# A scan, Fourier and expert layer on eight cores: full-row products for the scan's exponents, summed decays, a tap on ScalarE, loads on another queue

## The chip, the cores and the metric

One Trainium2 chip, all 8 of its cores; each core computes one of the 8 batch items, with no exchange. The metric is the time on the device in microseconds (us) of the slowest core. The engines of a core are called PE (TensorE, matrix products), ACT (ScalarE), DVE (VectorE), POOL (GpSimd) and SP (SyncE, which here only issues transfers). PEld is PE's loading of the stationary operand.

## The reference

One layer over 4096 tokens (and 256 context tokens) of width 1024:

```
mod = silu(c) @ w_mod + b_mod                       # six vectors; the same for the context
proj = modulate(rmsnorm(x)) @ w_in                  # z, xbc, dt, f
xbc = silu(conv5(xbc) + b)                          # depthwise over tokens, five taps, 2048 channels
y_f, y_b = ssd_scan(forward), ssd_scan(backward)    # 16 heads in 4 groups, chunks of 128 tokens
  seg    = a_cs[l] - a_cs[s], -inf above the diagonal
  y_diag = (C B^T * exp(seg)) @ (x * dt);  y_off = C @ state * exp(a_cs)
  state  = state * exp(a_cs[-1]) + B^T @ (x * dt * decay_to_end)
y = rmsnorm((y_f + y_b + d_skip * xs) * silu(z))
mix = concat(y, fourier_mixer(f)) @ w_out;  x = x + g1 * mix
experts: 32 of width 512, top 2 within the best of 4 groups, rows sorted into 96 blocks of 128
  y_block = (silu(xb @ w_eg[e]) * (xb @ w_eu[e])) @ w_ed[e]
out = rmsnorm(x + g2 * experts)
```

## The kernel before

The work is written by hand for every engine, with semaphores, as eight stages parted by barriers: first stage (pre), convolution (conv), Fourier (four), scan, output product (out), routing, experts, final sum. An engine's instructions run in the order in which its program has them, and each DMA queue's transfers are issued in the order of its engine's program.

**First stage.** 34 tiles of 128 tokens: ACT takes squares (L432) and scales (L443), PE transposes (L503), DVE multiplies (L552), POOL adds (L572) into uT. After the tiles 2, 5, ..., 23 PE computes one of the w_mod blocks 4 to 11 (L457, L458); blocks 0 to 3 come ahead of tile 0 (L452). All loads stand on SP's queue: w_mod by 2 MB blocks into two buffers (load_wm, each behind the products of the block before last), x by 0.5 MB tiles into NXT = 4 buffers (load_x).

**Convolution.** 16 blocks of 128 channels by 4356 tokens. For block cc PE projects into four PSUM banks in turn (project, L655), ACT copies them out (evict, L705), DVE makes the first tap (L768, tensor_scalar) and four more taps (L771), ACT applies Silu (L739, L740), PE transposes (turn, L666) and ACT copies the transposed tiles (tok, L713). ACT's order for a block: Silu of cc, then the nine copies of block cc + 2 with the five copies of transposed tiles of cc among them.

**Scan.** A backward pass makes the states of every chunk and stores them (hb_s), and beside it the rows from which exponents are made (xx; the left sides lh by left, L1292; the right sides rh by rows, L1213). The forward pass goes through 32 chunks j of 4 groups g, with u = 4j + g. For each u:

- PE, in this order: seg(u+1), off(u), then cb(j+1) where g = 0 or state(j+2) where g = 1, then diag(u). seg makes for both directions d a product with 32 rows (L1140) and adds the mask by a product with the identity (L1142) into one of three banks. off is L1165 and L1166; diag is eight products of 64 columns (L1176), two for each head, which add the directions in PSUM.
- ACT: two exponentials into eb (L1268), the copy of diag(u-1) out (L1227), and now and then cb's copy (L1220), the state's copy (L1207) and rows (L1213).
- DVE: the product of eb, both directions, with cbf into mt (L1337), then scale_off(u) (L1326) which reads off's bank; where g = 0 the decay of the state (L1287).
- POOL, for each chunk: xdd (L1019) and the sums (L1025, L1028). It also issues transfers that cast the experts' weights to bf16 into wgu (L597), and at j = 3 the loads of w_out.

**Experts.** 96 blocks in an order that goes round four streams of blocks with NSTR = 4 weight slots. A stream's slot is loaded again only where the expert changes. PE's order for block t: gate_up(t) (L1847), turn_rows(t+1) (L1836), down(t-1) (L1866), turn_act(t) (L1856). POOL issues for each t the gathers of gate and up weights Wgu (L1788), of the block's rows hsblk (L1794, NH = 4 buffers), and of Wd for t - 1.

## Time and profile before

| | |
|---|---|
| median of 3 runs | 3061.84 us (3060.95 to 3080.14) |
| the profiled execution | 3059.78 us, span of its slowest core (core 3) 3058.2 us |
| spans of the eight cores | 2984.2 to 3058.2 us |
| PE busy | 2178.9 us (71%) |
| DVE busy | 1494.9 us (49%) |
| ACT busy | 1163.4 us (38%) |
| POOL busy | 1103.6 us (36%) |
| stages on core 3, by the timeline | first to 275, convolution to 683, Fourier to 903, scan backward to 1098, forward to 1573, output to 2030, routing to 2091, experts to 2857, final to the end |

Lines as L1337 are lines of the kernel before. A share of busy time is a mean over stages with different limits. The granted clock is PE's, as a share of 2.4 GHz: 0.50 is 1.2 GHz. In a timeline, a record's length holds the time in which a matrix product drains while the next already runs, so the distance between two starts is what a product costs in a row of them; what stands in brackets is the idle time of the engine before the instruction and what ended it.

### The profile page before, as it was taken

To read this page: it belongs to the slowest core of one execution; us is meant where nothing else is said; L and a number is where in the kernel's file an instruction comes from. 1 tells how busy PE (TensorE), PEld (TensorE's weight loads), DVE (VectorE), ACT (ScalarE), POOL (GpSimd) and SP (SyncE) were. 2 spreads that over 40 slices of the span, in tenths; PEclk is the share of its full clock that TensorE was granted. 3 is DMA by queue.
4 is the path that set the end of the run, shared out by engine and by line. 5 is a ranking of instruction groups with operands and counts; after the bars stand their busy time and mean duration, and the time that the engine had idled before them with its cause. 6 is when DMAs were issued, how large, how long until landed. Compare 5 with 4: busy or idle time off the path is not lost.

```text
span 3058.2 us, 38514 instructions; the slowest of 8 cores (2984.2 to 3058.2 us)
## 1 busy us (share of the span) xinstructions
PE 2178.9 (71%) x11650; PEld 1077.3 (35%) x11650; DVE 1494.9 (49%) x1672; ACT 1163.4 (38%) x1869; POOL 1103.6 (36%) x746
## 2 busy tenths in 40 slices
PE   6456988737974476999968999935478779989200
PEld 1224444313332332333324555522234334445100
DVE  1124899882124355777744444464123223333457
ACT  2233565521013354666636767721122122223122
POOL 1223000000015444656546777722133234444322
PEclk8778999968987755555559999966789889999655
DMA  7455488929747768786785666519999997997798
GB/s 232 157 182 123 106 167 159 177 82 150 192 122 163 192 165 159 167 171 137 155 190 169 197 197 197 176 48 241 244 256 245 242 251 183 234 265 218 247 327 355
DMA packets 237051, 583.85 MB, mean 191 GB/s; under 512 B 33452, under 2 KB 132268, under 8 KB 216376
## 3 DMA queue, kind: packets, MB, share of 16 engines
q0 software_dynamic: 65744, 245.52, 39.9%
q1 hardware_dynamic: 171112, 335.87, 33.8%
q8 instruction: 105, 1.72, 0.3%
q14 instruction: 90, 0.74, 0.1%
HBM read 796.03 MB, written 221.51 MB: 333 GB/s over the span
## 4 chain that ended last, share of the span: by engine, by line
PE 36%; DMA 28%; DVE 17%; issue 6%; ACT 5%; POOL 4%; SPq 3%; another core or an unknown queue 1%; DVEq 0%; ACTq 0%; POOLq 0%
DMA sb_hsblk<-h_s,sb_tokidx 9%; PE ps_bank L1847 8%; DVE sb_acc L771 6%; DMA out<-sb_of 5%; PE ps_bank L1866 4%; PE ps_bank L1142 3%; PE ps_bank L1140 3%; DMA hb_s<-sb_hw 3%; DVE sb_mt L1337 2%; PE ps_bank L457 2%; POOL sb_x1t L1451 2%; PE ps_bank L836 2%; PE ps_bank L655 2%; DMA sb_xt<-x 2%; PE ps_bank L838 2%
## 5 line engine op out<-in xcount | busy, mean ns | idle before, releaser
L1847 PE MATMUL ps_bank<-sb_Wgu,sb_hTx 128*128 128x512 bf16 x1536 | 352.3, 383 | 0.9 <-ACT sb_hTx L1885 0.9
L771 DVE SCALAR_TENSOR_TENSOR sb_acc<-sb_pre,sb_cpar,sb_acc 128x4356 f32<-128x4356 bf16 x64 | 304.3, 4755 | 7.1 <-DVE sb_acc L771 0.5
L655 PE MATMUL ps_bank<-sb_uT,sb_wcb 128*128 128x512 bf16 (+1 forms) x1152 | 262.8, 386 | 10.3 <-ACT sb_pre L705 7.1
L1337 DVE TENSOR_TENSOR sb_mt<-sb_eb,sb_cbf 128x1024 bf16<-128x1024 f32 x128 | 231.0, 1805 | 13.6 <-ACT sb_eb L1268 13.6
L1866 PE MATMUL ps_bank<-sb_Wd,sb_actT 128*128 128x512 bf16 x768 | 209.4, 422 | 1.4 <-DVE sb_yblk L1912 1.4
L1847 PEld LDWEIGHTS ps_bank<-sb_Wgu,sb_hTx 128*128 128x128 bf16 x1536 | 148.1, 99 | 163.6 <-issue 8.1
L1788 POOL DMA_INDIRECT sb_Wgu<-wgu,sb_widx x96 | 95.5, 994 | 284.9 <-PE ps_bank L1836 168.6
L1885 ACT COPY sb_hTx<-ps_bank 128x512 bf16<-128x512 bf16 x96 | 56.4, 587 | 365.2 <-PE ps_bank L1836 363.7
L1912 DVE TENSOR_TENSOR sb_yblk<-ps_bank,sb_g 128x512 f32<-128x512 f32 x192 | 123.7, 686 | 137.9 <-PE ps_bank L1866 136.8
L1019 POOL TENSOR_TENSOR sb_xdd<-sb_xq,sb_dts 128x1024 bf16<-128x1024 bf16 x66 | 141.9, 2160 | 126.8 <-DMA sb_bq<-tok_s 84.4
L1921 DVE TENSOR_TENSOR sb_actb<-ps_bank,sb_sgb 128x512 bf16<-128x512 f32 x96 | 66.4, 692 | 246.3 <-PE ps_bank L1847 246.3
L1268 ACT ACTIVATE sb_eb<-ps_bank 128x512 f32<-128x512 f32 x256 | 150.0, 602 | 76.1 <-PE ps_bank L1142 76.0
L1836 PE MATMUL ps_bank<-sb_ident_b,sb_hsblk 128*128 128x128 bf16 x768 | 65.8, 235 | 147.1 <-DMA sb_hsblk<-h_s,sb_tokidx 146.8
L1025 POOL TENSOR_TENSOR sb_tmp<-sb_tmp 128x1024 f32<-128x1024 f32 x32 | 101.3, 3164 | 186.6 <-ACT sb_yout L1227 173.0
L1788 POOL DMA_INDIRECT sb_Wd<-w_ed,sb_widx x96 | 95.0, 989 | 189.6 <-PE ps_bank L1866 168.4
L655 PEld LDWEIGHTS ps_bank<-sb_uT,sb_wcb 128*128 128x128 bf16 x1152 | 114.9, 102 | 129.5 <-issue 30.1
L1142 PE MATMUL ps_bank<-sb_neg,sb_ident_b 128*128 128x512 bf16 x256 | 153.2, 598 | 0.0
L1140 PE MATMUL ps_bank<-sb_rh,sb_lh 32*128 32x512 bf16 x256 | 152.0, 594 | 0.5 <-ACT sb_eb L1268 0.4
L1326 DVE TENSOR_TENSOR sb_tmp<-ps_bank,sb_ea 128x512 f32<-128x512 f32 x128 | 88.2, 689 | 121.2 <-PE ps_bank L1166 121.1
L1086 PE MATMUL ps_bank<-sb_xdd,sb_bq 128*128 128x256 bf16 x264 | 65.2, 376 | 110.9 <-DVE ps_bank L1287 85.5
L572 POOL TENSOR_TENSOR sb_uT<-sb_utmp,sb_modT 128x1024 bf16<-128x1024 f32 x34 | 64.6, 1900 | 204.2 <-DVE sb_utmp L552 204.2
L1465 PE MATMUL ps_bank<-sb_wz,sb_utb 128*128 128x512 bf16 x512 | 123.8, 398 | 16.3 <-DMA sb_utb<-ut_s 16.3
(261 smaller groups left out, 4293.8 us busy)
## 6 DMA issues: line engine op xcount, KB each, us to landing
y_sorted<-sb_yblk SPq DMA_DIRECT2D x96, 512.0 KB
sb_xt<-x SPq DMA_DIRECT2D x64, 512.0 KB, 5.7
wgu<-w_eg POOLq DMA_DIRECT2D x32, 1024.0 KB, 28.4
wgu<-w_eu POOLq DMA_DIRECT2D x32, 1024.0 KB, 12.2
sb_wm<-w_mod SPq DMA_DIRECT2D x12, 2048.0 KB
sb_tabs<-dft_tab SPq DMA_DIRECT2D x4, 4096.0 KB, 24.1
sb_xq<-tok_s SPq DMA_DIRECT2D x16, 1024.0 KB, 10.0
y_s<-sb_yout SPq DMA_DIRECT2D x32, 512.0 KB, 4.9
```

Source lines behind the costliest of these rows:

```text
L655: mm = pe.matmul(psA[g % 4][:, 0:n], lhsT=wb[:, kc, j * 128:(j + 1) * 128], rhs=uT[:, kc, tok0:tok0 + n], start=(kc == 0), stop=(kc == KC ...
L771: dve.scalar_tensor_tensor(out=ab[:, :], in0=pb[:, tap:tap + CL], scalar=cpar[:, cc, tap:tap + 1], in1=ab[:, :], op0=ALU.mult, op1=ALU.add ...
L1019: pool.tensor_tensor(out=s64(xdd[k % 3][:, :]), in0=x64(xq[L % 2], ii), in1=bcast64(dtsv(3 if d == 0 else 5)[:, ORDER[d][n], d, :]), op=AL ...
L1140: pe.matmul(SEG[v % 3][:, :], lhsT=lh[d][gp, j * 128:(j + 1) * 128], rhs=rh[(j // 4) % 2][d][gp, :, ii * 128:(ii + 1) * 128], start=True, ...
L1142: pe.matmul(SEG[v % 3][:, :], lhsT=ident_b[:, :], rhs=neg[:, d, :, :].rearrange("p r l -> p (r l)"), start=False, stop=True).then_inc(s_se ...
L1268: act.activation(out=eb[u % 2][:, d, :], in_=SEG[v % 3][:, :], func=AF.Exp).then_inc(s_exp, 1)
L1337: dve.tensor_tensor(out=mt[u % 2][:, :, :].rearrange("p d (r l) -> p (d r) l", l=128), in0=eb[u % 2][:, :, :].rearrange("p d (r l) -> p (d ...
L1465: mm = pe.matmul(PZ[nb][:, :], lhsT=utb[k % 2][:, kc, tp(t)], rhs=wz[:, kc, nb * 512:(nb + 1) * 512], start=(kc == 0), stop=(kc == KC - 1))
L1788: pool.indirect_dma_start(out=wt[t % NSTR][:, :], out_offset=None, in_=src[:, :], in_offset=bass.IndirectOffsetOnAxis(ap=widx[:, b:b + 1], ...
L1847: mm = pe.matmul(dst[:, :], lhsT=hTb[t % 2][:, kc, :], rhs=Wgu[t % NSTR][:, off + kc * 512:off + (kc + 1) * 512], start=(kc == 0), stop=(k ...
L1866: mm = pe.matmul(pd[nb][:, :], lhsT=actT[t % 2][:, fc, :], rhs=Wd[t % NSTR][:, fc * D + nb * 512:fc * D + (nb + 1) * 512], start=(fc == 0) ...
L1912: dve.tensor_tensor(out=yblk[t % NY][:, nb * 512:(nb + 1) * 512], in0=pd[nb][:, :], in1=g12[:, 1, nb * 512:(nb + 1) * 512], op=ALU.mult).t ...
```

## The change

- First stage: load_wm moves from SP's program to POOL's (blocks 0 to 5 ahead of the tiles, block b + 2 behind the addition of the tile at which block b is computed). NXT is 7. The Fourier constants csf and w4f are loaded earlier, w_in's last columns behind tile 28 instead of 25.
- Convolution: the first tap is made by ACT (first_tap) behind the ninth copy of its block; DVE makes taps 1 to 4.
- Scan: the left side for group g is a [128, 512] tile that is zero outside the group's 32 rows (left(q, k), eight for each four chunks, two sets of buffers), so seg multiplies over 128 rows. All but the first eight left sides are made in the forward pass. The two directions of eb are added by DVE ahead of the product with cbf, which then is 512 columns wide; diag has four products. DVE's order is addition, scale_off(u), product.
- Experts: NH = 8; the rows of block t + 4 are gathered behind Wgu of block t. The one-hot tiles of the routing lie at another place in SBUF.

```diff
-                NXT = 4
+                NXT = 7
...
 (SP)
-            load_wm(0)
-            load_wm(1)
+            for i in range(4):
+                load_x(i)
             sp.dma_start(out=n2row[:, :], ...)
...
-                if i % 3 == 2 and 6 + (i - 5) // 3 < 12:
-                    load_wm(6 + (i - 5) // 3)
...
 (POOL)
+            for b in range(6):
+                load_wm(b)
             pool.wait_ge(s_sc, 2)
             for i in range(NTA):
...
+                if i in BLK_AFTER and BLK_AFTER[i] + 2 < 12:
+                    load_wm(BLK_AFTER[i] + 2)
...
 (ACT, convolution)
+            def first_tap(cc):
+                act.wait_ge(s_cev, 9 * cc + 9)
+                if cc >= 2:
+                    act.wait_ge(s_silu2, 2 * (cc - 1))
+                act.activation(out=acc[cc % 2][:, :], in_=pre[cc % 2][:, 0:CL], func=AF.Copy, scale=cpar[:, cc, 0:1]).then_inc(s_tap0, 1)
...
 (DVE, convolution)
-                dve.tensor_scalar(out=ab[:, :], in0=pb[:, 0:CL], scalar1=cpar[:, cc, 0:1], scalar2=None, op0=ALU.mult).then_inc(s_tap, 1)
+                dve.wait_ge(s_tap0, cc + 1)
...
 (PE, seg)
-                    pe.matmul(SEG[v % 3][:, :], lhsT=lh[d][gp, j * 128:(j + 1) * 128], rhs=rh[(j // 4) % 2][d][gp, :, ii * 128:(ii + 1) * 128],
+                    pe.matmul(SEG[v % 3][:, :], lhsT=lhq[(j // 4) % 2][d][:, g, ii * 128:(ii + 1) * 128], rhs=rh[(j // 4) % 2][d][:, :, ii * 128:(ii + 1) * 128],
...
 (PE, diag)
-                    for d in range(2):
-                        mm = pe.matmul(YB[:, r * 64:(r + 1) * 64], lhsT=mt[u % 2][:, d, r * 128:(r + 1) * 128],
-                                       rhs=xq[...], start=(d == 0), stop=(d == 1))
+                    mm = pe.matmul(YB[:, r * 64:(r + 1) * 64], lhsT=mt[u % 2][:, r * 128:(r + 1) * 128],
+                                   rhs=xq[...], start=True, stop=True)
...
 (DVE, forward pass)
+                dve.wait_ge(s_exp, 2 * u + 2)
+                dve.tensor_tensor(out=eb[u % 2][:, 0, :], in0=eb[u % 2][:, 0, :], in1=eb[u % 2][:, 1, :], op=ALU.add).then_inc(s_es, 1)
+                scale_off(u)
                 if g == 0:
                     dve.wait_ge(s_cbf, j + 1)
                 if u >= 2:
                     dve.wait_ge(s_dg, u - 1)
-                dve.wait_ge(s_exp, 2 * u + 2)
-                dve.tensor_tensor(out=mt[u % 2][:, :, :]..., in0=eb[u % 2][:, :, :]..., in1=cbf[j % 2][...].to_broadcast([128, 8, 128]), op=ALU.mult)
-                scale_off(u)
+                dve.wait_ge(s_es, u + 1)
+                dve.tensor_tensor(out=mt[u % 2][:, :]..., in0=eb[u % 2][:, 0, :]..., in1=cbf[j % 2][...].to_broadcast([128, 4, 128]), op=ALU.mult)
                 if g == 0 and j + 2 < LAST:
                     decay(1, j + 2)
+                if u % 2 == 0 and u // 16 + 1 < 8:
+                    left(u // 16 + 1, (u % 16) // 2)
...
 (POOL, experts)
-                pool.wait_ge(s_xhm, t - NH + 1)
-                gather_rows(pool, t)
+                if t + NH - NSTR < NB:
+                    pool.wait_ge(s_xhm, t - NSTR + 1)
+                    gather_rows(pool, t + NH - NSTR)
```

## Rows read from the trace of the kernel before

**Rows 1.** Busy time by stretch: engine us (x instructions), granted clock, DMA share, GB/s.
```profile
0.00:275.00 275.00, 157.78 (x596) 73.32 (x596) 70.99 (x126) 86.64 (x139) 65.05 (x41) 0.80 0.53 176
...
1330.00:1430.00 100.00, 95.26 (x460) 40.16 (x458) 77.47 (x71) 62.91 (x120) 58.58 (x27) 0.50 0.79 171
...
2100.00:2300.00 200.00, 133.64 (x724) 65.80 (x725) 45.52 (x78) 37.13 (x62) 56.81 (x58) 0.81 0.96 233
...
2500.00:2700.00 200.00, 182.90 (x1078) 92.86 (x1077) 69.18 (x119) 52.69 (x90) 86.24 (x88) 0.95 0.88 212
```

**Rows 2.** Timeline, first stage: start us, us, engine, line, operation [idle before].
```profile
179.31 1.06 ACT L432 ACTIVATE sb_junk<-sb_xt 128x1024 f32<-128x1024 f32 x1 [8.62 <-DMA sb_xt<-x]
...
203.03 1.06 ACT L432 ACTIVATE sb_junk<-sb_xt 128x1024 f32<-128x1024 f32 x1 [6.86 <-DMA sb_xt<-x]
...
216.41 0.62 PE L503 MATMUL ps_bank<-sb_ident_b,sb_xn 128*128 128x128 bf16 x8
...
232.69 0.62 PE L503 MATMUL ps_bank<-sb_ident_b,sb_xn 128*128 128x128 bf16 x8
```

**Rows 3.** Timeline, convolution stage, one channel block.
```profile
467.97 2.48 DVE L768 TENSOR_SCALAR sb_acc<-sb_pre,sb_cpar 128x4356 f32<-128x4356 bf16 x1
...
468.62 3.69 ACT L740 ACTIVATE sb_post<-sb_acc,sb_cpar 128x4096 bf16<-128x4096 f32 x1
470.56 19.33 DVE L771 SCALAR_TENSOR_TENSOR sb_acc<-sb_pre,sb_cpar,sb_acc 128x4356 f32<-128x4356 bf16 x4
472.22 1.32 ACT L705 CAST sb_pre<-ps_bank 128x256 bf16<-128x256 f32 x3
...
486.75 0.59 ACT L705 CAST sb_pre<-ps_bank 128x512 bf16<-128x512 f32 x1 [1.14 <-PE ps_bank L655]
```

**Rows 4.** Timeline, forward pass of the scan, one chunk and the next.
```profile
1289.10 1.22 DVE L1337 TENSOR_TENSOR sb_mt<-sb_eb,sb_cbf 128x1024 bf16<-128x1024 f32 x1
...
1289.33 3.19 POOL L1025 TENSOR_TENSOR sb_tmp<-sb_tmp 128x1024 f32<-128x1024 f32 x1 [5.60 <-ACT sb_yout L1227]
...
1291.57 0.69 DVE L1326 TENSOR_TENSOR sb_tmp<-ps_bank,sb_ea 128x512 f32<-128x512 f32 x1 [1.25 <-PE ps_bank L1166]
...
1293.37 2.73 DVE L1337 TENSOR_TENSOR sb_mt<-sb_eb,sb_cbf 128x1024 bf16<-128x1024 f32 x1
...
1307.48 2.73 DVE L1337 TENSOR_TENSOR sb_mt<-sb_eb,sb_cbf 128x1024 bf16<-128x1024 f32 x1
```

**Rows 5.** Timeline of PE in the forward pass, at the full clock, then at half.
```profile
1214.59 0.39 PE L1142 MATMUL ps_bank<-sb_neg,sb_ident_b 128*128 128x512 bf16 x1
1214.82 0.27 PE L1165 MATMUL ps_bank<-sb_hw,sb_CTq 128*128 128x256 bf16 x1
...
1215.04 0.40 PE L1176 MATMUL ps_bank<-sb_xq,sb_mt 128*128 128x64 bf16 x8
1215.37 0.39 PE L1140 MATMUL ps_bank<-sb_rh,sb_lh 32*128 32x512 bf16 x1
...
1230.36 0.60 PE L1140 MATMUL ps_bank<-sb_rh,sb_lh 32*128 32x512 bf16 x1
1230.89 0.61 PE L1142 MATMUL ps_bank<-sb_neg,sb_ident_b 128*128 128x512 bf16 x1
1231.29 0.42 PE L1165 MATMUL ps_bank<-sb_hw,sb_CTq 128*128 128x256 bf16 x1
```

**Rows 6.** Busy time by stretch, forward pass, around a fall of the clock.
```profile
1223.00:1224.00 1.00, 0.00 (x0) 0.00 (x0) 1.00 (x1) 0.00 (x0) 1.00 (x1) 1.00 0.00 0
...
1227.00:1228.00 1.00, 1.00 (x4) 0.37 (x4) 1.00 (x1) 1.00 (x3) 0.43 (x1) 0.60 0.97 205
```

**Rows 7.** Waits of PE, expert stage: us in total, times, longest.
```profile
PE ps_bank L1836 <- DMA sb_hsblk<-h_s,sb_tokidx: 146.8, 27, 18.4
```

**Rows 8.** Timeline, expert stage: one wait for a block's rows.
```profile
2334.68 1.01 PE L1836 MATMUL ps_bank<-sb_ident_b,sb_hsblk 128*128 128x128 bf16 x8 [8.42 <-DMA sb_hsblk<-h_s,sb_tokidx]
...
2339.33 3.93 PE L1847 MATMUL ps_bank<-sb_Wgu,sb_hTx 128*128 128x512 bf16 x16
```

More of the change, by code:

```diff
@@ L247, in build @@
                     eb = [sb("eb%d" % i, [128, 2, 512]) for i in range(2)]
-                    mt = [sb("mt%d" % i, [128, 2, 512], BF16) for i in range(2)]
+                    mt = [sb("mt%d" % i, [128, 512], BF16) for i in range(2)]
                     cbf = [sb("cbf%d" % i, [128, 512], BF16) for i in range(2)]
@@ L311, in build @@
             same = sb("same", [128, NB])
-        NH, NY = 4, 4
+        NH, NY = 8, 4
         with region():
@@ L332, in build @@
                 iota = sb("iota", [128, 128], F16)
-                rowoh = [sb("rowoh%d" % j, [128, NT, 128], F16) for j in range(2)]
+                rowoh = [nc.alloc_sbuf_tensor_at("sb_rowoh%d" % j, [128, NT, 128], F16, offset=dts_at + 8192 * j) for j in range(2)]
                 tokoh = [sb("tokoh%d" % j, [128, NT, NB], F16) for j in range(2)]
@@ L366, in build @@
         d_const, d_n2 = sem1("d_const"), sem1("d_n2")
-        d_wm = [sem1("d_wm%d" % i) for i in range(2)]
+        d_wm = [sem("d_wm%d" % i) for i in range(2)]
         d_x = [sem1("d_x%d" % i) for i in range(NXT)]
@@ L573, in pre_pool @@
                                    in1=modT[:, 0:8, which:which + 1].to_broadcast([128, KC, 128]), op=ALU.add).then_inc(s_uT, 1)
+                if i in BLK_AFTER and BLK_AFTER[i] + 2 < 12:
+                    load_wm(BLK_AFTER[i] + 2)
             pool.wait_ge(s_uT, NTA)
+            for i in range(2):
+                pool.wait_ge(d_wm[i], 32 * 6)
         d_cpar = sem2("d_cpar")
@@ L725, in conv_act @@
                     evict(cc, tb)
+                first_tap(cc)
             for q in range(5):
@@ L1288, in decay, with left @@
                                       op=ALU.mult).then_inc(s_hm, 1)
-            def left(b):
-                dve.wait_ge(s_xx, b + 1)
-                dve.tensor_scalar(out=lh[b % 2][:, (b // 2) * 512:(b // 2 + 1) * 512], in0=xx[b % 2][:, (b // 2) * 512:(b // 2 + 1) * 512],
-                                  scalar1=sel[:, 8:9], scalar2=sel[:, 9:10], op0=ALU.mult, op1=ALU.add).then_inc(s_lh, 1)
+            def left(q, k):
+                d, g = k // 4, k % 4
+                dve.wait_ge(s_xx, 2 * q + 2)
+                if q >= 2:
+                    dve.wait_ge(s_seg, 32 * (q - 1))
+                dve.tensor_scalar(out=lhq[q % 2][d][:, g, :], in0=xx[d][:, q * 512:(q + 1) * 512],
+                                  scalar1=sel[:, 12 + g:13 + g], scalar2=sel[:, 16 + g:17 + g], op0=ALU.mult, op1=ALU.add).then_inc(s_lh, 1)
             dve.tensor_scalar(out=lnd[:, :], in0=dts[:, 0, :], scalar1=1e-30, scalar2=None, op0=ALU.max).then_inc(s_lnd, 1)
@@ L1314, in scan_dve @@
                     dve.tensor_copy(out=ea[:, :, d, :], in_=dtsv(2 if d == 0 else 4)[:, 2:NTA, d, :]).then_inc(s_w, 1)
-                if n >= 1 and x_less_mid(n - 1) is not None:
-                    left(x_less_mid(n - 1))
+                if n >= 1 and x_less_mid(n - 1) in (2, 3):
+                    for k in range(4 * x_less_mid(n - 1) - 8, 4 * x_less_mid(n - 1) - 4):
+                        left(0, k)
             dve.wait_ge(s_w, 8)
@@ L2151, in _prep_inputs @@
     sel[:, 10], sel[:, 11] = -1.0 * (jj >= 1), -1.0 * (jj == 2)
+    for g4 in range(4):
+        mine = np.arange(128) // 32 == g4
+        sel[:, 12 + g4], sel[:, 16 + g4] = (half == 1) & mine, (half == 0) & mine
     m["sel"] = sel
```

58 lines of the change are left out of this document (24 added, 34 removed).

## The prediction

> **What bounds the kernel now.** I read the page's slices first, then the chain that ended last, then the table of stretches, and last the timelines of the four stages that the change touches. No engine bounds the whole: the eight stages have limits of their own, parted by barriers, so each is costed by itself and the sum made at the end. The first stage waits for loads: DMA is busy only 0.53 of it [rows 1], ScalarE waits 8.62 us for an x tile that stands on SP's queue behind 2 MB of w_mod [rows 2]. In the convolution VectorE runs without a gap. In the forward pass of the scan TensorE is busy 95 of 100 us, at a granted clock of 0.50 [rows 1]. The expert stage begins with TensorE waiting and DMA at 0.96, and gets to TensorE at 0.91 busy later [rows 1].
>
> **First stage (w_mod to GpSimd's queue, seven x buffers).** Three tiles and one w_mod block take 23.7 us where they wait for x (179.31 to 203.03 in [rows 2]) and 16.3 us where the x tiles are there (216.41 to 232.69 in [rows 2]). After the change SP carries x alone and stays up to seven tiles ahead, so the second price should hold everywhere. Some six of the periods are starved: 6 x 7.4 = 44 us. The load it asks for is 3.5 MB in 16.3 us, 225 GB/s, and the stage's 176 GB/s at 0.53 share [rows 1] leave room. GpSimd now issues a load behind the addition for its tile and waits there for the w_mod matmuls; queued behind is the next addition, for which VectorE waits, but both stand behind the same matmuls already. At the very start x and two w_mod blocks now share DMA where w_mod went first: about 3 us later. The Fourier constants only change place on SP, with slack. Term: -41 (bounds -25 and -48).
>
> **Convolution (first tap to ScalarE).** Now one channel block is 2.48 + 19.33 us of VectorE, pitch 21.8. VectorE alone would come down to 19.4, a gain of 2.4 x 16 = 38. But the new instruction stands on ScalarE between the last copy out of PSUM and the next block's Silu. Silu: 467.97 to 472.22, 4.2 us. From the first copy to the end of the last, paced by TensorE, 472.22 to 487.3, 15.1 us. The first tap, 4356 elements at the Silu's 3.69 us for 4096, is 3.9 us [rows 3]. TensorE cannot run more than four banks ahead, so these stand in a line: 23.2 us. ScalarE's loop becomes the bound, 1.4 us longer, for some ten blocks: +13. The first two blocks start some 3 us later; the last three have no transposes and do get VectorE's 2.4 us each: -7. Term: +9. Bounds: -6 if TensorE stays at the full clock in the loop, +22 if waits for stores that are hidden now come on top.
>
> **Scan, forward pass.** One chunk (four groups) takes 14.11 us (1293.37 to 1307.48 in [rows 4]), 32 of them.
> What is taken away: a 32-row product is followed by the full one after 0.53 us, while a full one is followed by the next after 0.40 us (half clock) [rows 5]: the weight load is hidden only behind a full product. So four steps of a group save 0.13 each, and four of eight products of 64 columns another 0.28: 0.8 us of TensorE a group. The Trainium skill ("TensorE: Matmul & The Clock Gate", Why this matters for your kernels) has one 32-row matmul take as long as one of 128 rows; by that the first saving would be nothing, a group would be 0.3 to 0.5 us longer than below and the sum some 45 us higher, 3117 (counted with rival 1). The row disagrees by those 0.13 us, and the sum goes by the row.
> What is added on VectorE: the 1024-element product of 1.22 us [rows 4] becomes an addition and a product of 512, by the same rate 0.62 each, so nothing is gained there, and a left side every second group costs 0.4.
> What is moved counts most. Before, the product for group u needs only the exponents and runs while TensorE does seg(u+1) and off(u); diag(u) finds it done. After, VectorE's order is addition, scale_off(u), product, and scale_off(u) needs off(u), which stands directly ahead of diag(u) on TensorE. So TensorE idles in every group for scale_off (0.61 pitch of a 0.69 record, [rows 4]), the product (0.62) and about 0.3 of hand-overs. Only cb and the state products fit into this hole. The cycle at half clock: diag 0.3 + seg 1.7 + off 0.6 to its end + 0.1 + 0.61 + 0.62 + 0.2 = 4.1 us, 16.5 a chunk. At the full clock, by a step of 0.23 after a full product and 0.33 for eight small ones [rows 5]: 0.17 + 0.9 + 0.4 + 0.1 + 0.61 + 0.62 + 0.2 = 3.0, 12.0 a chunk.
> On top comes GpSimd. Its three large additions of a chunk (3.19 us in [rows 4]) shut out a VectorE instruction that reads two SBUF operands: 2.73 us instead of 1.22, while the scaling from PSUM keeps 0.69 [rows 4]. Now each group has two such instructions, both near the critical cycle: 3 x 1.3 = 3.9 us at the full clock, where there is least slack, and half of it at half clock, as the addition has slack there. That gives 15.9 and 18.3 us a chunk. Had GpSimd no hold, 12.0; had each operation the full 2.2 us of hold, 18.6 and more.
> The Trainium skill ("SBUF — State Buffer", SBUF: two separate sides) says the pair is an exclusive lock for VectorE instructions with two SBUF inputs; it would put the new addition under it as well. No row shows that addition.
>
> **Expert stage (rows eight ahead).** TensorE waits 27 times, 146.8 us, at the turning of a block's rows [rows 7]. The rows land behind their block's 2 MB of weights in the same queue, so the wait names rows and means weights. With rows there, TensorE turns them and does the down products of the block before while the weights still come. In [rows 8] that is the stretch from 2334.68 to 2339.33, 4.6 us. If every wait gave it back, 27 x 4.6 = 124. But DMA is at 0.96 for the first half [rows 1], and its bytes stay the same: there only 4% of some 400 us, 16 us, can go. In the rest DMA has slack, 0.88 [rows 1], and three or four bursts of loads can each give some 3 us. Term: -27 (bounds 0 and -75). Placing the one-hot tiles elsewhere costs nothing: no instruction of it changes.
>
> **Sum.** -41 + 9 + 71 - 27 = +12. Against the profiled execution, 3059.78 us (span 3058.2 and 1.6 around it), that is 3072. The median of the three runs is 2 us higher; I leave it in the rounding and predict 3072.
>
> **Rivals.** (1) Slower: the clock stays at half in the forward pass, because the new holes break up TensorE's work as fast as full rows fill it. Against: the clock did rise once even with 32-row products. 18.3 instead of 16.5 is +58: 3130. It decides for slower from 17.1 us a chunk. (2) The expert stage gives far more: waits for weights become shorter because down products free weight slots earlier, and DMA at 0.96 hides idle engines. -75 instead of -27: 3024. For: 27 waits; against: the share. (3) GpSimd's holds fall beside TensorE's work, so that a chunk costs 12 to 13 us at the full clock; the pass gives back 50 instead of costing 71: 2951. Against: the chain has a hole in each group, so any hold of the product shows. Half of it gives 3010. (4) The w_mod loads on GpSimd's queue come slower, and the first stage gains 15 only: 3098.
>
> **How the numbers follow.** The forecast and what lies within 20 us of it: 0.38. Rival 1: 0.22; rival 2: 0.13; rival 3, whole or half: 0.17; rival 4: 0.10. Within 1% (31 us), about what a measurement of this kernel can tell, is 3031 to 3092. The forecast's share lies inside it, with a little of it above: same 0.37. Faster is rivals 2 and 3: 0.29. Slower is rivals 1 and 4 and the rest of the forecast: 0.34. The range leaves out rival 3 where it holds whole, and the ends where several rivals add up: 2990 to 3142.
>
> **What would show it.** First stage: w_mod blocks every 16 us and the barrier some 41 us earlier. Convolution: VectorE idle before its first tap instruction, pitch 22 to 23 us. Forward pass: TensorE's small products waiting over 1.2 us for VectorE's product in every group, and 15 to 18 us a chunk. Experts: TensorE's waits move from the turning of rows to the gate products. The prediction is wrong if TensorE finds that product ready, or if DMA is not what holds the first half of the experts.

## The result, and the profile after

| | before | after |
|---|---|---|
| median | 3062.15 us (10 runs) | 3133.89 us (9 runs) |
| the profiled execution | 3059.78 us | 3133.09 us, span 3131.6 us (core 2) |
| spans of the eight cores | 2984.2 to 3058.2 us | 3048.6 to 3131.6 us |

The ratio is 1.0223, 95% interval 1.0188 to 1.0258: the change costs 2.2%, some 70 us, where +10 us was forecast. (Comparisons leave disturbed runs out; the medians of the table hold all.)

The stages are parted best by marks that every core has: the end of the last w_mod product, the first and the end of the last of VectorE's tap instructions, the first and the end of the last product into mt, the first gate product, the end of the last down product. Each number is the mean over the eight cores of the profiled execution:

| us | before | after | difference |
|---|---|---|---|
| start to VectorE's first tap instruction | 303.3 | 268.6 | -34.7 |
| convolution, VectorE's first to last tap instruction | 358.0 | 380.8 | +22.8 |
| to the first product of the forward pass | 429.6 | 433.3 | +3.7 |
| forward pass | 461.8 | 544.7 | +82.9 |
| to the first gate product (output, routing) | 538.2 | 532.7 | -5.5 |
| experts | 721.7 | 714.7 | -7.0 |
| final sum | 217.1 | 214.0 | -3.1 |
| mean span | 3029.6 | 3088.8 | +59.2 |

In the kernel after, ScalarE's first tap (3.9 us) stands ahead of VectorE's first tap instruction. Counted from the first tap on either engine, the head is 38.8 us shorter and the convolution 26.9 us longer.

The slowest core is 73 us behind that of before; the rest of that is the spread of the cores. So the loss is the forward pass and the convolution, and the head of the program gave back little more than a third of it. Busy time by stretch of the kernel after (engine us (x instructions) for PE, PEld, DVE, ACT, POOL; granted clock; DMA share; GB/s), the same stretches as in [rows 1]:

```profile
0.00:275.00 275.00, 189.67 (x978) 91.76 (x979) 75.72 (x132) 100.27 (x157) 93.55 (x72) 0.85 0.65 193
1330.00:1430.00 100.00, 60.31 (x279) 27.01 (x278) 78.76 (x95) 51.70 (x100) 45.99 (x23) 0.63 0.52 119
2100.00:2300.00 200.00, 122.76 (x682) 59.99 (x680) 90.21 (x236) 31.91 (x53) 65.59 (x66) 0.77 0.79 207
2500.00:2700.00 200.00, 165.40 (x937) 81.51 (x935) 59.88 (x105) 45.63 (x79) 76.75 (x79) 0.92 0.98 248
```

In the second row TensorE is busy 60 of 100 us, against 95 before: it no longer bounds the pass, and no other engine is at 90 either. That is the sign of a chain with waits in it. The first row shows the loads denser, 0.65 of DMA against 0.53.

**First stage.** The timeline of the kernel after, against [rows 2]:

```profile
163.25 9.11 PE L442 MATMUL ps_bank<-sb_wm,sb_svb 128*128 128x512 f32 x16
...
179.09 9.71 PE L442 MATMUL ps_bank<-sb_wm,sb_svb 128*128 128x512 f32 x16
188.74 1.12 PE L443 MATMUL ps_bank<-sb_bmr,sb_oner 1*128 1x512 f32 x2
189.79 0.62 PE L488 MATMUL ps_bank<-sb_ident_b,sb_xn 128*128 128x128 bf16 x8
```

A block and three tiles take 15.8 us (163.25 to 179.09), the price that was expected everywhere, and the tile after the last block is turned at 189.79 where [rows 2] has 232.69: 43 us earlier on these two cores.

**Convolution.** One channel block of the kernel after, against [rows 3]:

```profile
440.78 3.92 ACT L710 ACTIVATE sb_acc<-sb_pre,sb_cpar 128x4356 f32<-128x4356 bf16 x1
...
444.80 19.33 DVE L775 SCALAR_TENSOR_TENSOR sb_acc<-sb_pre,sb_cpar,sb_acc 128x4356 f32<-128x4356 bf16 x4 [4.53 <-ACT sb_acc L710]
445.01 3.69 ACT L746 ACTIVATE sb_post<-sb_acc,sb_cpar 128x4096 bf16<-128x4096 f32 x1
448.61 1.31 ACT L704 CAST sb_pre<-ps_bank 128x256 bf16<-128x256 f32 x3
...
463.93 0.58 ACT L704 CAST sb_pre<-ps_bank 128x512 bf16<-128x512 f32 x1 [1.14 <-PE ps_bank L653]
464.66 3.92 ACT L710 ACTIVATE sb_acc<-sb_pre,sb_cpar 128x4356 f32<-128x4356 bf16 x1
...
468.69 9.62 DVE L775 SCALAR_TENSOR_TENSOR sb_acc<-sb_pre,sb_cpar,sb_acc 128x4356 f32<-128x4356 bf16 x2 [4.55 <-ACT sb_acc L710]
```

Read ScalarE's round: first tap at 440.78, Silu to 448.6, nine copies to 464.5, the next first tap at 464.66. 23.88 us, where one block of before had 21.84, and VectorE now stands still 4.5 us in each block. VectorE waits longest for the third block, whose first tap stands behind a whole round of ScalarE. That wait in the kernel after, then in that of before:

```profile
325.95 19.33 DVE L775 SCALAR_TENSOR_TENSOR sb_acc<-sb_pre,sb_cpar,sb_acc 128x4356 f32<-128x4356 bf16 x4 [14.66 <-ACT sb_acc L710]
```
```profile
358.77 2.49 DVE L768 TENSOR_SCALAR sb_acc<-sb_pre,sb_cpar 128x4356 f32<-128x4356 bf16 x1 [3.02 <-ACT sb_post L739]
```

**Forward pass.** TensorE and VectorE of the kernel after for two groups, first at the full clock, then at half:

```profile
1345.79 0.28 PE L1178 MATMUL ps_bank<-sb_xq,sb_mt 128*128 128x64 bf16 x4 [0.80 <-DVE sb_mt L1348]
...
1346.13 0.38 PE L1143 MATMUL ps_bank<-sb_rh,sb_lhq 128*128 128x512 bf16 x1
...
1347.10 0.27 PE L1169 MATMUL ps_bank<-sb_hbr,sb_CTq 128*128 128x256 bf16 x1
...
1347.48 0.69 DVE L1333 TENSOR_TENSOR sb_tmp<-ps_bank,sb_ea 128x512 f32<-128x512 f32 x1 [1.34 <-PE ps_bank L1169]
1348.09 0.68 DVE L1348 TENSOR_TENSOR sb_mt<-sb_eb,sb_cbf 128x512 bf16<-128x512 f32 x1
...
1349.02 0.37 PE L1178 MATMUL ps_bank<-sb_xq,sb_mt 128*128 128x64 bf16 x4 [1.65 <-DVE sb_mt L1348]
...
1351.23 0.42 PE L1169 MATMUL ps_bank<-sb_hbr,sb_CTq 128*128 128x256 bf16 x1
...
1351.76 0.69 DVE L1333 TENSOR_TENSOR sb_tmp<-ps_bank,sb_ea 128x512 f32<-128x512 f32 x1 [1.77 <-PE ps_bank L1169]
1352.37 0.68 DVE L1348 TENSOR_TENSOR sb_mt<-sb_eb,sb_cbf 128x512 bf16<-128x512 f32 x1
1352.59 2.66 POOL L1029 TENSOR_TENSOR sb_tmp<-sb_tmp 128x1024 f32<-128x1024 f32 x1 [9.45 <-DVE sb_tmp L1333]
1352.96 2.83 DVE L1341 TENSOR_TENSOR sb_eb<-sb_eb 128x512 f32<-128x512 f32 x1
1353.30 0.37 PE L1178 MATMUL ps_bank<-sb_xq,sb_mt 128*128 128x64 bf16 x4 [1.65 <-DVE sb_mt L1348]
...
1356.72 1.83 DVE L1348 TENSOR_TENSOR sb_mt<-sb_eb,sb_cbf 128x512 bf16<-128x512 f32 x1
```

Follow the brackets: the small products (L1178) wait for the product (L1348), which stands behind the scaling (L1333), which waits for the state products (L1169), which stand directly ahead of the small products. That is a ring with one of everything in it. It takes 3.23 us at the full clock (1345.79 to 1349.02) and 4.28 us at half (1349.02 to 1353.30); the mean chunk is 544.7 / 32 = 17.0 us, against 461.8 / 32 = 14.4. While GpSimd's additions run, one sum (2.83 us) and one product (1.83 us) of VectorE a chunk last longer; below they are called held. The other sums and products, and all scalings from PSUM, keep 0.68 to 0.69.

**Experts.** TensorE's waits in the expert stage of the kernel after (us in total, times, longest), against [rows 7]:

```profile
PE ps_bank L1879 <- DMA sb_Wd<-w_ed,sb_widx: 65.8, 23, 7.8
PE ps_bank L1860 <- DMA sb_Wgu<-wgu,sb_widx: 53.2, 17, 5.8
PE ps_bank L1849 <- DMA sb_hsblk<-h_s,sb_tokidx: 23.2, 1, 23.2
```

Of the 27 waits at the turning of rows, 146.8 us, one is left, the first (23.2 us). 119 us of waits for weights stand in place of the others, 142 us in all.

### The profile page after: what moved, and what is told of

Read it like the earlier page. It is cut to its first block, busy times and chain, and to the rows that moved or that the text cites. A ratio compares the mean times of both kernels' runs of the same rounds, so it can differ in the third digit from the quotient of the medians.

```text
span 3131.6 us, 37900 instructions; the slowest of 8 cores (3048.6 to 3131.6 us)
## 1 busy us (share of the span) xinstructions
PE 2107.1 (67%) x11138; PEld 1055.5 (34%) x11138; DVE 1515.4 (48%) x1832; ACT 1220.3 (39%) x1885; POOL 1097.7 (35%) x770
## 4 chain that ended last, share of the span: by engine, by line
PE 37%; DMA 31%; DVE 10%; issue 8%; ACT 7%; POOL 4%; SPq 2%; DVEq 0%; ACTq 0%; POOLq 0%
DMA sb_Wd<-w_ed,sb_widx 8%; PE ps_bank L653 7%; PE ps_bank L1860 5%; DMA sb_Wgu<-wgu,sb_widx 5%; DMA out<-sb_of 5%; DVE sb_mt L1348 4%; DMA hb_s<-sb_hw 3%; PE ps_bank L1143 3%; PE ps_bank L1879 3%; PE ps_bank L1145 3%; PE ps_bank L442 2%; PE ps_bank L840 2%; POOL sb_x1t L1463 2%; PE ps_bank L842 2%; DMA sb_xsk<-tok_s 1%
## 5 line engine op out<-in xcount | busy, mean ns | idle before, releaser
L1860 PE MATMUL ps_bank<-sb_Wgu,sb_hTx 128*128 128x512 bf16 x1536 | 372.8, 399 | 54.7 <-DMA sb_Wgu<-wgu,sb_widx 53.2
L1029 POOL TENSOR_TENSOR sb_tmp<-sb_tmp 128x1024 f32<-128x1024 f32 x32 | 85.0, 2657 | 303.6 <-DVE sb_tmp L1333 303.6
L1178 PE MATMUL ps_bank<-sb_xq,sb_mt 128*128 128x64 bf16 x512 | 43.7, 219 | 211.6 <-DVE sb_mt L1348 211.6
L1023 POOL TENSOR_TENSOR sb_xdd<-sb_xq,sb_dts 128x1024 bf16<-128x1024 bf16 x66 | 128.7, 1960 | 121.9 <-DMA sb_bq<-tok_s 107.2
L1341 DVE TENSOR_TENSOR sb_eb<-sb_eb 128x512 f32<-128x512 f32 x128 | 155.5, 1215 | 16.7 <-ACT sb_eb L1270 16.5
L1333 DVE TENSOR_TENSOR sb_tmp<-ps_bank,sb_ea 128x512 f32<-128x512 f32 x128 | 88.5, 691 | 126.4 <-PE ps_bank L1169 126.4
L1289 DVE TENSOR_TENSOR ps_bank<-ps_bank,sb_dts 128x512 f32<-128x512 f32 x128 | 82.5, 689 | 130.3 <-ACT sb_hw L1209 119.9
L1911 ACT COPY sb_actT<-ps_bank 128x512 bf16<-128x512 bf16 x96 | 56.2, 585 | 221.8 <-PE ps_bank L1869 220.5
L1145 PE MATMUL ps_bank<-sb_neg,sb_ident_b 128*128 128x512 bf16 x256 | 141.3, 552 | 0.0
L1143 PE MATMUL ps_bank<-sb_rh,sb_lhq 128*128 128x512 bf16 x256 | 137.3, 536 | 4.4 <-issue 0.8
L1229 ACT COPY sb_yout<-ps_bank 128x256 f32<-128x256 f32 x128 | 47.6, 372 | 229.0 <-PE ps_bank L1178 222.8
## 6 DMA issues: line engine op xcount, KB each, us to landing
sb_tabs<-dft_tab SPq DMA_DIRECT2D x4, 4096.0 KB, 22.8
```

Of the source, the lines that this page charges most:

```text
L1023: pool.tensor_tensor(out=s64(xdd[k % 3][:, :]), in0=x64(xq[L % 2], ii), in1=bcast64(dtsv(3 if d == 0 else 5)[:, ORDER[d][n], d, :]), op=AL ...
L1143: pe.matmul(SEG[v % 3][:, :], lhsT=lhq[(j // 4) % 2][d][:, g, ii * 128:(ii + 1) * 128], rhs=rh[(j // 4) % 2][d][:, :, ii * 128:(ii + 1) * ...
L1145: pe.matmul(SEG[v % 3][:, :], lhsT=ident_b[:, :], rhs=neg[:, d, :, :].rearrange("p r l -> p (r l)"), start=False, stop=True).then_inc(s_se ...
L1341: dve.tensor_tensor(out=eb[u % 2][:, 0, :], in0=eb[u % 2][:, 0, :], in1=eb[u % 2][:, 1, :], op=ALU.add).then_inc(s_es, 1)
L1860: mm = pe.matmul(dst[:, :], lhsT=hTb[t % 2][:, kc, :], rhs=Wgu[t % NSTR][:, off + kc * 512:off + (kc + 1) * 512], start=(kc == 0), stop=(k ...
```

## The experiments

Every ratio is to the kernel before, run on the same chip beside it (there a median of 3082 to 3086 us); the kernel after stands at 1.0223. Below, "forward" and "convolution" are the stages between the marks above, mean of the eight cores of one profiled execution. How far such a mean can be trusted shows where the code of a stage is that of before: over the kernels of experiments 2 to 4 and before the convolution is 358.0 to 359.7 us, but the experts are 721.7 to 733.5 us, so a few us there are not to be read as a gain or a loss.

### What makes the forward pass longer: order, sum, rows

**1. The product ahead of scale_off again** (in the kernel after):

```diff
                 dve.tensor_tensor(out=eb[u % 2][:, 0, :], ... op=ALU.add).then_inc(s_es, 1)
-                scale_off(u)
 ...
                 dve.tensor_tensor(out=mt[u % 2][:, :]..., op=ALU.mult).then_inc(s_mt, 1)
+                scale_off(u)
```

> The changed kernel with one step moved back: in the forward pass VectorE does the sum, then the product sb_mt, and only then scale_off, as before the change. Theory A (the moved step): in the changed kernel TensorE waits at each of the four small products (0.96 to 2.45 us, from sb_mt) because the product stands behind scale_off, which itself waits for TensorE's state products; with the product ahead these waits nearly go, and a chunk falls from 17.0 us to what VectorE needs, 13 to 13.5 us (78.8 us busy in 100 us at 16.8 us a chunk = 13.2). Over 32 chunks 110 to 125 us: about 3134 - 110 = 3024 us, between 3010 and 3040. Rival B (the clock or GpSimd's holds set the pace, not the order): the waits only change their name and a chunk stays above 16.5 us: 3115 to 3135 us.

Measured: ratio 1.0015 (0.9992 to 1.0039), 2.1% or 64 us below the kernel after. Forward 491.6 us, 15.4 us a chunk. The stretch, and one chunk's held instructions:

```profile
1330.00:1430.00 100.00, 59.52 (x322) 27.66 (x322) 90.45 (x107) 56.29 (x115) 47.19 (x24) 0.81 0.75 149
```
```profile
1352.79 2.65 DVE L1347 TENSOR_TENSOR sb_mt<-sb_eb,sb_cbf 128x512 bf16<-128x512 f32 x1
...
1357.71 2.92 DVE L1341 TENSOR_TENSOR sb_eb<-sb_eb 128x512 f32<-128x512 f32 x1
```

Theory A holds in its mechanism: one line moved takes most of the loss away, and the clock rises with it (0.81 on this core, 0.74 to 0.75 on cores 0, 2, 4 and 6, against 0.63 to 0.64). It missed the size. VectorE, now at 90 of 100 us, is the bound, and two instructions a chunk stand under GpSimd for 2.0 and 2.2 us; I had left the holds at what the slack chain of the kernel after showed.

**2. The same order in the kernel before, nothing else:**

```diff
+                scale_off(u)
                 if g == 0:
                     dve.wait_ge(s_cbf, j + 1)
 ...
                 dve.tensor_tensor(out=mt[u % 2][:, :, :]..., op=ALU.mult).then_inc(s_mt, 1)
-                scale_off(u)
```

> The kernel before with one line moved: in the forward pass VectorE does scale_off ahead of the product, as in the changed kernel; no summed decays, 32-row exponents, 8 small products a group. Theory A (the place of scale_off is what makes TensorE wait, the sum adds little): every group ends in a wait for scale_off and the product, and as nothing lies beside them at the half clock a group is 2.13 us of exponents, 0.42 of state products, 0.69 and 1.22 us on VectorE, some 0.3 us of signals and the start of the small products, 4.8 to 5.1 us; a chunk 20 to 22 us, forward pass 190 to 250 us longer, ratio 1.06 to 1.08. Rival B (the sum, with its wait for its own end, is what costs): the chunk stays below the 19.2 us that it had with sum and order together, ratio below 1.045.

Measured: 3302.94 us in the profiled execution (another took 3312.13) against a median of 3082.94 us for before, ratio about 1.07; there is no interval. Forward 691.4 us, 21.6 us a chunk:

```profile
1330.00:1430.00 100.00, 63.26 (x292) 23.79 (x290) 42.26 (x48) 41.09 (x79) 37.60 (x18) 0.50 0.48 106
```

Theory A, in the middle of its range. The moved line by itself costs 230 us, more than three times what the whole change costs. No engine is near its limit: VectorE is busy 42 of 100 us, TensorE 63.

**3. Only the summed decays** (sum, scale_off, product; four small products a group; exponents from 32 rows as before):

```diff
-                    for d in range(2):
-                        mm = pe.matmul(YB[...], lhsT=mt[u % 2][:, d, ...], ..., start=(d == 0), stop=(d == 1))
+                    mm = pe.matmul(YB[...], lhsT=mt[u % 2][:, ...], ..., start=True, stop=True)
```

> The kernel before with only the summed decays: sum, scale_off, product in that order on VectorE, 4 small products a group, while the exponent products still read 32 rows. Theory A (waits of the moved step come on top of whatever clock is granted, and 32 rows keep it at half): all groups then take what the changed kernel's half-clock groups take, 4.3 us, and a chunk 17.5 to 18.2 us: forward pass +110 to +130 us, 3170 to 3190 us. Rival B (rows don't matter for the clock, the gaps do): the same two-speed pattern as in the changed kernel, 17.0 us a chunk, clock 0.63: 3062 + 82 = 3144 us, between 3135 and 3155.

Measured: ratio 1.0471 (1.0434 to 1.0507). Forward 613.7 us, 19.2 us a chunk, clock 0.50 in the stretch:

```profile
1330.00:1430.00 100.00, 66.69 (x248) 22.36 (x246) 64.71 (x74) 44.93 (x87) 41.39 (x22) 0.50 0.48 111
```

Theory A as to the clock, and a chunk 1 us longer than its upper end: I had costed the groups at what 128-row products take, and a 32-row one takes 0.53 instead of 0.43 us (below). Against experiment 2 the sum gives 78 us back: its shorter product and half the small products.

**4. Only the exponents over 128 rows** (in the kernel before):

```diff
-                    pe.matmul(SEG[v % 3][:, :], lhsT=lh[d][gp, ...], rhs=rh[...][d][gp, :, ...], start=True, stop=False)
+                    pe.matmul(SEG[v % 3][:, :], lhsT=lhq[...][d][:, g, ...], rhs=rh[...][d][:, :, ...], start=True, stop=False)
 ...
+                if u % 2 == 0 and u // 16 + 1 < 8:
+                    left(u // 16 + 1, (u % 16) // 2)
```

> The kernel before with only the exponent products over all 128 rows (left side zero outside its group, its eight parts a block on VectorE every second group); both decays are still multiplied separately, 8 small products a group. Theory A (the few rows keep the granted clock low): the clock of the forward pass rises from 0.50 to 0.75 or more, TensorE's stream no longer bounds it, and VectorE does with about 10.9 us (77.4 us in 100 at 14.11 us a chunk) plus 1.3 us for the left parts plus holds, 12.5 to 13 us a chunk: 32 x 1.3 = 42 us less, 3020 us, between 3005 and 3040. Rival B (the clock stays at half whatever the rows, as the stream is as long as before): 14.1 us a chunk, 3055 to 3075 us, the left parts hidden.

Measured: ratio 0.9904 (0.9866 to 0.9942), 30 us faster than before. Forward 432.4 us, 13.5 us a chunk:

```profile
1330.00:1430.00 100.00, 65.43 (x498) 33.77 (x497) 91.91 (x92) 65.30 (x134) 63.13 (x28) 0.85 0.80 178
```

The clock goes from 0.50 to 0.85, and rival B is out. The chunk falls by 0.9 us, not 1.3, as VectorE at 92 of 100 us takes over. Beside experiment 1 this settles a second thing: without the sum a chunk is 13.5 us, with it 15.4. The sum makes VectorE issue a third instruction a group and saves only TensorE's time, which is no longer short. The holds grow too: by the lengths of all products and sums in the pass they add 3.9 us a chunk with the sum (2.1 to products, 1.8 to sums) and 2.4 without it.

### What the clock and the holds are worth in the kernel after

**5. TensorE's waits filled:**

```diff
+                for k in range(2 if g == 1 else 6):
+                    pe.matmul(YB[:, 256:512], lhsT=ident_b[:, :], rhs=neg[:, 0, 0:2, :]..., start=True, stop=True)
                 pe.wait_ge(s_mt, u + 1)
```

> The changed kernel with work added: ahead of each wait for the product TensorE does 6 products of 128x256 (2 in the second group) into columns of the output bank that nobody reads, 0.64 us at the full clock, 1.3 us at half, inside a wait of 1.65 to 2.4 us. Theory A (the long waits of TensorE lower the clock, and the clock makes two of four groups last 4.3 instead of 3.3 us): the clock rises from 0.63 to 0.8 or more, all groups last 3.3 us, a chunk 15 to 15.5 us: 50 to 65 us less than the changed kernel, ratio to before 1.001 to 1.007. Rival B (the clock follows something else, or the added products cost what they give): clock at 0.6 or so, chunk 17 us or more, ratio 1.02 or above.

Measured: ratio 1.0116 (1.0059 to 1.0173), about 33 us below the kernel after. Forward 514.1 us, 16.1 us a chunk:

```profile
1330.00:1430.00 100.00, 63.87 (x432) 36.62 (x430) 84.05 (x102) 53.43 (x108) 46.02 (x24) 0.91 0.66 161
```
```profile
1352.44 0.28 PE L1180 MATMUL ps_bank<-sb_xq,sb_mt 128*128 128x64 bf16 x4 [0.89 <-DVE sb_mt L1350]
...
1355.62 0.28 PE L1180 MATMUL ps_bank<-sb_xq,sb_mt 128*128 128x64 bf16 x4 [0.89 <-DVE sb_mt L1350]
...
1361.13 0.28 PE L1180 MATMUL ps_bank<-sb_xq,sb_mt 128*128 128x64 bf16 x4 [3.05 <-DVE sb_mt L1350]
```

More work, less time. The clock rises to 0.91: with TensorE's waits partly filled it no longer falls as before, theory A. But the gain is half of what it gave: of a chunk's four groups two are 3.2 us and one is 5.5 (1355.62 to 1361.13), with a wait of 3.05 us for a held product. At the full clock the holds come onto the ring.

**6. GpSimd's sums cut to 8 columns:**

```diff
-                pool.tensor_tensor(out=t2[:, 0, :], in0=t2[:, 0, :], in1=t2[:, 1, :], op=ALU.add)...
+                pool.tensor_tensor(out=t2[:, 0, 0:8], in0=t2[:, 0, 0:8], in1=t2[:, 1, 0:8], op=ALU.add)...
```

> The changed kernel with GpSimd's two sums of the forward pass cut to 8 of 1024 columns, so most of the output's sums is left out; waits and counts stay. It prices the holds: in the changed kernel one sum and one product of VectorE a chunk last 2.83 and 1.83 us where the others last 0.69. Theory A (the holds stand mostly beside TensorE's groups; only the held product is on the chain): 1.1 to 1.5 us less a chunk, 35 to 50 us less in all, ratio to before 1.006 to 1.011. Rival B (the holds are what makes the chunk long, through the granted clock after the long waits): the clock rises from 0.63 and the chunk falls below 14.5 us, 80 us less or more, ratio below 0.998.

(This kernel leaves out most of the output's sums.) Measured: ratio 1.0219 (1.0130 to 1.0308), no difference shown from the kernel after. Forward 539.4 us, 5 us less. GpSimd 18 us busy instead of 46, the sum on VectorE 0.69 us throughout, and:

```profile
1330.00:1430.00 100.00, 65.70 (x281) 28.48 (x280) 57.27 (x94) 52.13 (x100) 18.50 (x23) 0.55 0.50 124
```

Neither theory. Most of the held product's 1.1 us a chunk went (0.35 is left over the pass), and the clock fell from 0.63 to 0.55. That the lower clock took the gain back is worked out, not shown by a run of its own: a clock of 0.55 is a tenth of the time at full, so four groups of the ring are about 4 x (0.1 x 3.23 + 0.9 x 4.28) = 16.7 us, and 16.9 were measured; at 0.63 the same sum gives 16.0 and with the held product 17.1, where the kernel after has 17.0. Taking the holds away is worth 5 us of the stage here; filling the waits, with the clock that it brings, is worth 31.

### The other three parts

**7. The first tap back on VectorE** (in the kernel after):

```diff
-                    first_tap(cc + 2)
 ...
+                dve.tensor_scalar(out=ab[:, :], in0=pb[:, 0:CL], scalar1=cpar[:, cc, 0:1], ..., op0=ALU.mult).then_inc(s_tap, 1)
```

> The changed kernel with the first tap of the convolution back on VectorE; all else as changed. Theory A: ScalarE's round (4.2 us of silu, 16 us of evictions paced by TensorE, 3.9 us of the first tap) set the 23.88 us of a channel block; with the tap on VectorE it is 21.84 us again, 11 blocks x 2.04 = 22 us less, less what the start gains: 3112 to 3118 us. Rival B: the wait for the stored rows in the last third (10 us at one block) and VectorE's late start take the gain back, so that no more than 8 us go: 3126 to 3134 us.

Measured: ratio 1.0149 (1.0115 to 1.0183), 0.7% or some 23 us below the kernel after; convolution 364.8 us instead of 380.8. 16 us from the stage by VectorE's marks, 20 counted from ScalarE's first tap (384.9 us): theory A. Its 364.8 us is still 7 above before: see experiment 8.

**8. Only the first stage changed:**

```diff
-                NXT = 4
+                NXT = 7
 ...
+                pool.dma_start(out=wm[b % 2][:, :, :], in_=w_mod_v[...]).then_inc(d_wm[b % 2], 16)
```

> The kernel before with only the first stage changed: w_mod's blocks on GpSimd's queue, seven row buffers, the small Fourier weights loaded at the start. Theory A (what leaves the head of the program stays gone, since every later stage starts from the one before it): the last block ends 41 us earlier and the whole kernel is 35 to 45 us shorter, ratio 0.985 to 0.989. Rival B (the later stages give it back: the expert weights that GpSimd casts between the stages or the stored rows come no earlier and the wait appears at them): less than 15 us, ratio above 0.995.

Measured: ratio 0.9936 (0.9895 to 0.9976), 20 us (7 to 32). Between the two theories, and the marks say why: the first tap instruction comes 37.5 us earlier, but the convolution is 365.3 us instead of 358.0. The waits of ScalarE in the convolution, of this kernel and then of before (core 0 of the one, core 3 of the other):

```profile
ACT sb_tokb L710 <- DMA tok_s<-sb_tokb: 31.3, 4, 11.1
```
```profile
ACT sb_tokb L713 <- DMA tok_s<-sb_tokb: 15.8, 3, 10.2
```

The stores of the transposed tiles make ScalarE wait 31.3 us in four places instead of 15.8 us in three; over the eight cores it is 28.0 us instead of 17.8. With the 7 us of the convolution, 30 of the 37.5 us are left, which is inside the interval of the measured gain. The experts took 731.0 us instead of 721.7, but so they did in experiments 2 to 4 (728.8 to 733.5), whose first stage is that of before: these 9 us don't belong to this part.

**9. Only the experts:** `NH, NY = 8, 4` and the gathers of rows eight ahead, in the kernel before.

> The kernel before with only the experts changed: rows gathered eight blocks ahead. Theory A (the transfers as a whole bound the experts; the waits for the rows turn into waits for the gate and down weights, as the changed kernel's 128 us of such waits say): 0 to 12 us less, ratio 0.996 to 1.000. Rival B (the wait for the rows, 146.8 us in 27 cases before, is one of order in GpSimd's queue): 27 us or more less, ratio 0.991 or below.

Measured: ratio 1.0010 (0.9991 to 1.0030), nothing. Its waits of TensorE in the stage, against [rows 7]:

```profile
PE ps_bank L1849 <- DMA sb_Wgu<-wgu,sb_widx: 76.2, 19, 7.0
PE ps_bank L1868 <- DMA sb_Wd<-w_ed,sb_widx: 50.1, 19, 5.5
PE ps_bank L1838 <- DMA sb_hsblk<-h_s,sb_tokidx: 19.0, 1, 19.0
```

145 us of waits, as 147 before. Theory A: earlier rows move the waits to the weights and shorten nothing, which fits loads that are the limit as a whole.

### Towards a kernel that beats both

**10. Rows, first stage and experts** (experiments 4, 8 and 9 in one; neither the sum nor the tap on ScalarE).

> The kernel before with three parts of the change: full-row exponent products, the first stage, and the expert rows eight ahead; without the summed decays and without the first tap on ScalarE. Theory A (the two parts left out are the ones that cost): the gains add, 41 us at the head, 28 us in the forward pass (466 to 430 us less the earlier end of a wait) and about 10 us in the experts, 75 to 85 us less than before, ratio 0.972 to 0.976. Rival B (the gain of the forward pass is used up by an earlier start of the routing and experts against the same transfers): 45 to 60 us, ratio 0.980 to 0.986.

Measured: ratio 0.9845 (0.9802 to 0.9889), 48 us, rival B's size: the parts bring 30 + 20 + 0, as they did alone. Theory A had added gains of stages, and the times of whole kernels did not follow them.

**11. The same, and the first tap on ScalarE in nine pieces:**

```diff
                     for tb in range(9):
                         evict(cc + 2, tb)
 ...
+                        if tb >= 1:
+                            first_tap(cc + 2, tb - 1)
+                    first_tap(cc + 2, 8)
```

> As the kernel with full rows, first stage and experts, and with the convolution's first tap on ScalarE, but in nine pieces, each right after the next eviction instead of one 3.92 us instruction after the last. Theory A (what costs in the changed kernel is that the whole first tap stands at the end of ScalarE's round, behind the last eviction): the pieces lie in the 0.7 to 1.1 us in which ScalarE waits for TensorE ahead of an eviction, the round falls to about 16 + 4.2 + 0.6 us and a channel block to 20 to 20.8 us, below the 21.84 us of before: 12 to 20 us less than the kernel without the tap on ScalarE, ratio 0.967 to 0.971. Rival B (TensorE's own 18 us a block and the pieces' fixed cost make the round 22 us or more): no gain or a loss of up to 15 us against it.

Measured: ratio 0.9809 (0.9773 to 0.9845). Its interval overlaps that of kernel 10, so the whole kernels don't tell them apart, and theory A's ratio (0.967 to 0.971) was missed; but the stage shows its gain of 12 to 20: convolution 350.3 us instead of 363.5. VectorE in the middle of it:

```profile
375.79 38.58 DVE L781 SCALAR_TENSOR_TENSOR sb_acc<-sb_pre,sb_cpar,sb_acc 128x4356 f32<-128x4356 bf16 x8 [0.24 <-ACT sb_acc L712]
424.25 38.58 DVE L781 SCALAR_TENSOR_TENSOR sb_acc<-sb_pre,sb_cpar,sb_acc 128x4356 f32<-128x4356 bf16 x8 [9.87 <-ACT sb_acc L712]
463.76 38.58 DVE L781 SCALAR_TENSOR_TENSOR sb_acc<-sb_pre,sb_cpar,sb_acc 128x4356 f32<-128x4356 bf16 x8 [0.94 <-ACT sb_acc L712]
```

Two blocks run without a gap, 19.3 us each; then comes a wait of 9.9 us, for ScalarE, which in this stage waits 37.0 us in five places for the tile store. By the same marks, the same work on the same engine costs 16 us in one place and gains 13 in another.

**12. The left sides on ScalarE as well** (in kernel 11, `left` becomes an Identity activation behind `rows`, with the same scale and bias).

> As the kernel with full rows, first stage, experts and the first tap in pieces, and with the left sides of the exponent products made by ScalarE in the forward pass instead of VectorE. Theory A (VectorE, 90.3 us busy in 100, bounds the forward pass; two left parts of 0.8 us a chunk go to ScalarE, 62 us busy): 1.2 to 1.6 us less a chunk, 40 to 50 us less in all, ratio 0.965 to 0.969. Rival B (the held products of VectorE, or ScalarE's exponentials coming later behind two instructions of 0.82 us, take the gain): no more than 10 us, ratio 0.978 to 0.983.

Measured: ratio 0.9729 (0.9695 to 0.9763), median 2999.97 us against 3082.94 us: the fastest of all, 2.7% below before and 4.8% below the kernel after. Forward 413.3 us, 12.9 us a chunk. The gain over kernel 11 is 23 us in the stage, half of theory A's. The stretch, and VectorE's waits in it:

```profile
1330.00:1430.00 100.00, 63.02 (x492) 31.75 (x489) 76.03 (x78) 71.62 (x143) 64.18 (x28) 0.86 0.77 158
```
```profile
L1359 DVE TENSOR_TENSOR sb_mt<-sb_eb,sb_cbf 128x1024 bf16<-128x1024 f32 x31 | 51.7, 1666 | 11.8 <-ACT sb_eb L1284 11.8
```

On this core VectorE falls to 76 of 100 us and now waits 11.8 us for exponentials, which rival B had named.

## Why the prediction came out as it did

The forecast of 3072 was 62 us low. The measured 3134 lies within the range (2990 to 3142), near its upper end. That it lies 4 us from the value of rival 1 (3130) is luck: rival 1 had 18.3 us a chunk, 17.0 were measured, and misses in other stages made up the rest. Point by point:

- *First stage, -41.* Right in the mechanism (15.8 us a block, 43 us earlier on the profiled cores, 38 to 39 on the mean). Mis-sized as an end-to-end gain: the sum took a stage's gain as the kernel's, and alone it is worth 20 us (7 to 32; experiment 8).
- *Convolution, +9.* The ring was the right one, and the price of the tap exact (3.92 against 3.9 us). The round came out at 23.88 us, not 23.2, because the copies take 15.9 instead of 15.1 us. On ten blocks that is +20 instead of +13. On the profiled cores the start costs 4 us (forecast 3), the last three blocks give back 7 as forecast, and the third block starts 6.5 us later than the shorter blocks before it allow for, which no term had. The waits for stores, which the upper bound of +22 allowed for, did not grow in this kernel: 16.4 us over the eight cores against 17.8 before. They grow where the stage starts earlier without the whole tap on ScalarE (experiments 7, 8 and 11), so 16 us for the tap and 7 for the earlier start, as experiment 7 has them, are not parts of one sum.
- *Forward pass, +71.* The step that counted most, the moved line, is shown: experiment 1 takes it back (-64 us), experiment 2 makes it alone (+230 us). Its ring was costed at 3.0 and 4.1 us and measures 3.23 and 4.28. The holds were costed three a chunk; on the ring there is one at the low clock, and at the full clock 16.1 us a chunk came out (experiment 5, clock 0.91) where 15.9 stood. The term failed in the share of the clock: full for three quarters was my guess, the row says 0.63, which is full for a quarter. By my own two prices, 15.9 and 18.3, that would be 17.7 us a chunk; 17.0 came out because the half-clock price had too much hold in it, so two misses partly cancel, and that is luck. 17.0 us instead of 16.5 is 16 us of the pass. Against them, 10 us go because the chunk that I read (14.11 us) was shorter than the mean of before (14.4), and 6 are added because the gain that I took for the early wait for loads did not show: 12 in all.
- *The rows.* Experiments 2 and 3 keep 32 rows and stay at 0.50; experiment 4 changes the rows alone and has 0.85. I had written that full rows "may raise" the clock, and then given the pass no gain in the case that nothing else is touched, which is the one worth having.
- *Experts, -27.* Failed: 0 (experiment 9), the lower bound. The waits changed their name and kept their sum (146.8, then 145 us in experiment 9 and 142 in the kernel after). No row stood behind the gain that I gave the second half of the stage, "three or four bursts".
- *Rival 1* was right that the holes keep the clock down, and wrong that it stays at half; *rival 3* is refuted in this kernel: a chunk takes 17.0 us, and 16.9 even where the large holds are taken away (experiment 6), not 12 to 13; *rival 4* by the timeline, as GpSimd's queue carried w_mod in time.

So the 62 us over the forecast are, by the marks and counted from the first tap on either engine: 18 in the convolution, 12 in the forward pass, 20 in the experts and 2 in the first stage, less 5 that the three stretches without a change gave, and about 14 in the slowest core's distance from the mean, which no term had. The 20 of the experts are the least sure of these, as that stage differs by 12 us between kernels with the same code for it.

## What to carry to other kernels

Before moving an instruction on an in-order engine, write down the ring: who waits for it, and whether that one stands behind the thing it waits for. One line here was worth 64 to 230 us, more than any other part. Work put on a second engine belongs into its waits, in pieces, not at the end of its round (+16 us whole, -13 us in nine pieces). And a saving on an engine that another part of the same change has just relieved is worth nothing: with the clock up, the sum saved TensorE and charged VectorE.
